# Token slots per expert round: 96 against 128 in a two-layer transformer with routed experts

### What is the reference?

```python
def moe_swiglu(h, w_router, w_gate, w_up, w_down):
    B, S, D = h.shape                                   # 1, 256, 1024
    hf = h.reshape(B * S, D)
    logits = (hf @ w_router).astype(jnp.float32)
    top_v, top_i = lax.top_k(logits, TOP_K)             # 2 of 8
    top_w = jax.nn.softmax(top_v, axis=-1)
    gates = jnp.sum(jax.nn.one_hot(top_i, N_EXPERTS, dtype=jnp.float32) * top_w[..., None], axis=1)
    out = jnp.zeros_like(hf)
    for e in range(N_EXPERTS):
        out = out + gates[:, e:e + 1] * swiglu(hf, w_gate[e], w_up[e], w_down[e])
    return out.reshape(B, S, D)
```

### Which lines change?

The slot tile of an expert becomes 128 wide instead of 96. Tiles, evictions, `pick`, the transposes and the stationary sides of the matmuls grow with it, partitions 96 to 127 are used too, and at most two rounds of turns are possible instead of three.

```diff
-SLOTS = 96
-ROUNDS_MAX = -(-SEQ // SLOTS)
...
-        hgT_hi = sb("hgT_hi", [P, KT, SLOTS], F32R, offset=o); o += KT * SLOTS * 4
-        hgT_lo = sb("hgT_lo", [P, KT, SLOTS], F32R, offset=o); o += KT * SLOTS * 4
+        hgT_hi = sb("hgT_hi", [P, KT, P], F32R, offset=o); o += KT * P * 4
+        hgT_lo = sb("hgT_lo", [P, KT, P], F32R, offset=o); o += KT * P * 4
...
-        mT_hi = sb("mT_hi", [P, 2 * SLOTS], F32R, offset=o); o += 2 * SLOTS * 4
-        mT_lo = sb("mT_lo", [P, 2 * SLOTS], F32R, offset=o); o += 2 * SLOTS * 4
-        pick = sb("pick", [P, NT, SLOTS], F32R, offset=at_ada)
+        mT_hi = sb("mT_hi", [P, FB], F32R, offset=o); o += FB * 4
+        mT_lo = sb("mT_lo", [P, FB], F32R, offset=o); o += FB * 4
+        pick = sb("pick", [P, NT, P], F32R, offset=at_ada)
...
-                                   bank[2 + half][:, 0:4 * SLOTS].rearrange("p (k n) -> p k n", k=4),
+                                   bank[2 + half][:, :].rearrange("p (k n) -> p k n", k=4),
...
-                    act.activation(m_silu[0:SLOTS, :], bank[4 + b % 2][0:SLOTS, 0:FB], ACT.Silu).then_inc(m_sl, 1)
+                    act.activation(m_silu[:, :], bank[4 + b % 2][:, 0:FB], ACT.Silu).then_inc(m_sl, 1)
...
-                    act.activation(mT_hi[:, :], bank[6][:, FB * (b % 2):FB * (b % 2) + 2 * SLOTS], ACT.Copy).then_inc(m_th, 1)
+                    act.activation(mT_hi[:, :], bank[6][:, FB * (b % 2):FB * (b % 2) + FB], ACT.Copy).then_inc(m_th, 1)
...
-            for again in range(1, ROUNDS_MAX):
-                then(dve.tensor_scalar(rounds_f[:, again:again + 1], most[:, 0:1], float(SLOTS * again), float(NE),
-                                       ALU.is_gt, ALU.mult))
-            then(dve.tensor_tensor(rounds_f[:, 0:1], rounds_f[:, 1:2], rounds_f[:, 2:3], ALU.add))
+            then(dve.tensor_scalar(rounds_f[:, :], most[:, :], float(P), float(NE), ALU.is_gt, ALU.mult))
...
-                                last = pe.matmul(dst[:, SLOTS * k:SLOTS * k + SLOTS], src[:, a, c0:c0 + P], pick[:, a, :],
+                                last = pe.matmul(dst[:, P * k:P * k + P], src[:, a, c0:c0 + P], pick[:, a, :],
...
-                        pe.matmul(dst, put[0:SLOTS, a, :], y_hi[0:SLOTS, cols], start=True, stop=False)
-                        last = pe.matmul(dst, put[0:SLOTS, a, :], y_lo[0:SLOTS, cols], start=False, stop=True)
+                        pe.matmul(dst, put[:, a, :], y_hi[:, cols], start=True, stop=False)
+                        last = pe.matmul(dst, put[:, a, :], y_lo[:, cols], start=False, stop=True)
...
-                                last = three(bank[4 + b % 2][0:SLOTS, :].rearrange("p (g n) -> p g n", g=2),
+                                last = three(bank[4 + b % 2][:, :].rearrange("p (g n) -> p g n", g=2),
                                              hgT_hi[:, k, :], hgT_lo[:, k, :], wh, wl, k == 0, k == KT - 1)
...
-                                c0 = FB * ((b - 1) % 2) + SLOTS * c
-                                last = pe.transpose(bank[6][:, c0:c0 + SLOTS], m_act[0:SLOTS, P * c:P * c + P],
-                                                    ident[0:SLOTS, 0:SLOTS])
+                                last = pe.transpose(bank[6][:, FB * ((b - 1) % 2) + P * c:FB * ((b - 1) % 2) + P * c + P],
+                                                    m_act[:, P * c:P * c + P], ident[:, :])
...
-                                last = three(bank[half][0:SLOTS, :], mT_hi[:, SLOTS * c:SLOTS * c + SLOTS],
-                                             mT_lo[:, SLOTS * c:SLOTS * c + SLOTS],
+                                last = three(bank[half][:, :], mT_hi[:, P * c:P * c + P], mT_lo[:, P * c:P * c + P],
                                              hi_of(s)[:, cols], lo_of(s)[:, cols],
```

More of the change, by code:

```diff
@@ L258, in trunk @@
         slot_gate = sb("slot_gate", [P, 1], offset=o); o += 32
-        slot_of = sb("slot_of", [P, NT, ROUNDS_MAX * NE + 1], offset=o); o += 224
-        gate_of = sb("gate_of", [P, NT, ROUNDS_MAX * NE + 1], offset=o); o += 224
+        slot_of = sb("slot_of", [P, NT, 2 * NE + 1], offset=o); o += 160
+        gate_of = sb("gate_of", [P, NT, 2 * NE + 1], offset=o); o += 160
         logit = sb("logit", [P, NT, NE], offset=o); o += 64
@@ L270, in trunk @@
         mask = sb("mask", [P, NT, NE], offset=o); o += 64
-        most = sb("most", [P, ROUNDS_MAX], offset=o); o += 32
-        rounds_f = sb("rounds_f", [P, ROUNDS_MAX], offset=o); o += 32
+        most = sb("most", [P, 1], offset=o); o += 32
+        rounds_f = sb("rounds_f", [P, 1], offset=o); o += 32
         rounds = sb("rounds", [P, 1], I32, offset=o); o += 32
@@ L537, in _ @@
             sp.wait_ge(rounds_done, 1)
-            n_turns = sp.value_load(rounds[0:1, 0:1], min_val=NE, max_val=ROUNDS_MAX * NE)
+            n_turns = sp.value_load(rounds[0:1, 0:1], min_val=NE, max_val=2 * NE)
             with sp.If(n_turns > NE):
-                with sp.Fori(NE, n_turns) as turn:
-                    load_expert(turn & (NE - 1), turn)
+                with sp.Fori(0, NE) as e:
+                    load_expert(e, e + NE)
             for a in range(NT):
@@ L953, in expert_out_hi @@
                 for half in range(2):
-                    act.activation(y_hi[0:SLOTS, CB * half:CB * half + CB], bank[half][0:SLOTS, :], ACT.Copy,
-                                   scale=slot_gate[0:SLOTS, 0:1]).then_inc(m_yh, 1)
+                    act.activation(y_hi[:, CB * half:CB * half + CB], bank[half][:, :], ACT.Copy,
+                                   scale=slot_gate[:, 0:1]).then_inc(m_yh, 1)
             then(act.activation(scratch[:, :], eps_col[:, :], ACT.Silu))
@@ L963, in _ @@
             act.wait_ge(rounds_done, 1)
-            n_turns = act.value_load(rounds[0:1, 0:1], min_val=NE, max_val=ROUNDS_MAX * NE)
+            n_turns = act.value_load(rounds[0:1, 0:1], min_val=NE, max_val=2 * NE)
             gathered_hi(0)
@@ L1001, in _ @@
                         act.wait_ge(pick_mm, i + 1)
-                        act.activation(put[0:SLOTS, :, :], bank[7][0:SLOTS, 0:2 * P].rearrange("p (a n) -> p a n", a=NT),
+                        act.activation(put[:, :, :], bank[7][:, 0:2 * P].rearrange("p (a n) -> p a n", a=NT),
                                        ACT.Copy).then_inc(put_done, 1)
-                        act.activation(slot_gate[0:SLOTS, :], bank[7][0:SLOTS, 2 * P:2 * P + 1], ACT.Copy).then_inc(put_done, 1)
+                        act.activation(slot_gate[:, :], bank[7][:, 2 * P:2 * P + 1], ACT.Copy).then_inc(put_done, 1)
                 silu_of(NBLK - 1)
@@ L1365, in _ @@
             then(dve.tensor_tensor(hit[:, :, :, :], hit[:, :, :, :], w12[:, :, :].unsqueeze(3).to_broadcast([P, NT, 2, NE]), ALU.mult))
-            then(dve.memset(gate_of[:, :, ROUNDS_MAX * NE:ROUNDS_MAX * NE + 1], 0.0))
-            for again in range(ROUNDS_MAX):
+            then(dve.memset(gate_of[:, :, 2 * NE:2 * NE + 1], 0.0))
+            for again in range(2):
                 then(dve.tensor_tensor(gate_of[:, :, NE * again:NE * again + NE], hit[:, :, 0, :], hit[:, :, 1, :], ALU.add))
-            then(dve.memset(slot_of[:, :, ROUNDS_MAX * NE:ROUNDS_MAX * NE + 1], -1.0))
+            then(dve.memset(slot_of[:, :, 2 * NE:2 * NE + 1], -1.0))
             dve.wait_ge(count_mm, 1)
@@ L1374, in _ @@
                                           scalar=1.0, in1=mask[:, :, :], op0=ALU.add, op1=ALU.mult))
-            for again in range(1, ROUNDS_MAX):
-                then(dve.tensor_scalar(slot_of[:, :, NE * again:NE * again + NE], slot_of[:, :, 0:NE],
-                                       -1.0 - SLOTS * again, None, ALU.add))
+            then(dve.tensor_scalar(slot_of[:, :, NE:2 * NE], slot_of[:, :, 0:NE], -1.0 - P, None, ALU.add))
             then(dve.tensor_scalar(slot_of[:, :, 0:NE], slot_of[:, :, 0:NE], -1.0, None, ALU.add))
@@ L1382, in make_pick @@
                 for a in range(NT):
-                    dve.tensor_scalar(pick[:, a, :], slot_no[:, 0:SLOTS], slot_of[:, a, i], None, ALU.is_equal)\
+                    dve.tensor_scalar(pick[:, a, :], slot_no[:, :], slot_of[:, a, i], None, ALU.is_equal)\
                        .then_inc(pick_done, 1)
@@ L1390, in gathered_lo @@
                     dve.tensor_copy(hgT_lo[:, 4 * half:4 * half + 4, :],
-                                    bank[(5, 7)[half]][:, 0:4 * SLOTS].rearrange("p (k n) -> p k n", k=4)).then_inc(ga_lo, 1)
+                                    bank[(5, 7)[half]][:, :].rearrange("p (k n) -> p k n", k=4)).then_inc(ga_lo, 1)
             def expert_out_lo(turn):
@@ L1396, in expert_out_lo @@
                     dve.wait_ge(m_yh, turn * 2 + (half + 1))
-                    dve.scalar_tensor_tensor(out=y_lo[0:SLOTS, CB * half:CB * half + CB], in0=bank[half][0:SLOTS, :],
-                                             scalar=slot_gate[0:SLOTS, 0:1], in1=y_hi[0:SLOTS, CB * half:CB * half + CB].bitcast(F32),
```

(25 more changed lines are left out.)

### What did one profiled run look like?

One profiled execution on the slowest core, in us unless ns is written; L12 is line 12 of the kernel. 1 busy time (PEld: TensorE's weight loads), 2 busy tenths in 40 slices (PEclk: granted clock), 3 DMA queues, 4 the chain that ended last, 5 costly groups with the idle time before them and its releaser, 6 DMA issues.

```text
span 1382.8 us, 18387 instructions
## 1 busy us (share of the span) xinstructions
PE 1288.2 (93%) x5861; PEld 946.2 (68%) x5861; DVE 1141.8 (83%) x1412; ACT 839.4 (61%) x1199; POOL 119.3 (9%) x109
## 2 busy tenths in 40 slices
PE   5798879999979879999999999999999999999995
PEld 2566658888867667667777677677667677677764
DVE  2998688888558876898898998998997998998986
ACT  2344544444435453677776777777776776776774
POOL 3223021211013303000000000000000000000000
PEclk8999999999999998999999999999999999999998
DMA  9995447989728624599999999999999999999960
GB/s 294 388 386 182 152 168 245 312 295 339 242 90 273 222 92 137 191 366 341 332 366 340 329 368 340 332 369 334 334 342 345 347 345 344 351 341 329 366 227 30
DMA packets 275083, 398.41 MB, mean 288 GB/s; under 512 B 6356, under 2 KB 209116, under 8 KB 275044
## 3 DMA queue, kind: packets, MB, share of 16 engines
q1 hardware_dynamic: 273732, 393.82, 83.3%
q0 software_dynamic: 1312, 4.11, 1.1%
HBM read 396.85 MB, written 1.05 MB: 288 GB/s over the span
## 4 chain that ended last, share of the span: by engine, by line
PE 75%; DVE 15%; issue 4%; ACT 3%; SPq 1%; DMA 1%; POOL 1%; DVEq 0%; POOLq 0%; ACTq 0%
PE bank L1478 22%; PE bank L1479 22%; PE bank L1480 22%; DVE ada_acc L1081 5%; DVE w_lo L1027 4%; PE bank L1779 2%; DVE more_lo L1027 1%; SPq L515 1%; DMA raw<-in_w_ada 1%; PE bank L1832 1%; DVE h_tok L1106 1%; PE bank L1513 1%; ACT w_hi L711 1%; PE bank L1793 1%; PE bank L1794 1%
## 5 line engine op out<-in xcount | busy, mean ns | idle before, releaser
L1027 DVE TENSOR_TENSOR w_lo<-raw,w_hi 128x1024 fp32r<-128x1024 f32 x386 | 478.4, 1244 | 77.3 <-ACT w_hi L711 75.0
L711 ACT ACTIVATE w_hi<-raw 128x1024 fp32r<-128x1024 f32 x386 | 402.4, 1052 | 109.3 <-PE bank L1480 105.1
L1027 DVE TENSOR_TENSOR more_lo<-raw,more_hi 128x1024 fp32r<-128x1024 f32 x264 | 308.3, 1218 | 0.0
L711 ACT ACTIVATE more_hi<-raw 128x1024 fp32r<-128x1024 f32 x264 | 259.9, 1047 | 0.5
L1478 PE MATMUL bank<-w_hi,hT_hi 128*128 128x512 f32 x400 | 163.5, 409 | 29.4 <-DVE w_lo L1027 26.0
L1479 PE MATMUL bank<-w_hi,hT_lo 128*128 128x512 f32 x400 | 159.4, 399 | 0.0
L1480 PE MATMUL bank<-w_lo,hT_hi 128*128 128x512 f32 x400 | 159.4, 398 | 0.0
L1478 PE MATMUL bank<-more_hi,hgT_hi 128*96 128x512 f32 x368 | 150.6, 409 | 1.8 <-DVE more_lo L1027 1.8
L1479 PE MATMUL bank<-more_hi,hgT_lo 128*96 128x512 f32 x368 | 146.2, 397 | 0.0
L1480 PE MATMUL bank<-more_lo,hgT_hi 128*96 128x512 f32 x368 | 145.1, 394 | 0.0
L1081 DVE SCALAR_TENSOR_TENSOR ada_acc<-raw,silu_c,ada_acc 128x512 f32<-128x512 f32 x152 | 124.0, 816 | 13.9 <-DMA raw<-in_w_ada 7.5
(11 more groups left out here) (239 smaller groups left out, 1822.6 us busy)
## 6 DMA issues: line engine op xcount, KB each, us to landing
raw<-in_moe_w_gate SPq DMA_DIRECT2D x88, 1024.0 KB, 6.7
raw<-in_moe_w_up SPq DMA_DIRECT2D x88, 1024.0 KB, 9.1
raw<-in_moe_w_down SPq DMA_DIRECT2D x88, 1024.0 KB, 6.5
raw<-in_w_ada SPq DMA_DIRECT2D x48, 1024.0 KB, 11.0
raw<-in_w_in SPq DMA_DIRECT2D x20, 1024.0 KB, 12.5
raw<-in_ffn_w_gate SPq DMA_DIRECT2D x11, 1024.0 KB, 5.5
raw<-in_ffn_w_up SPq DMA_DIRECT2D x11, 1024.0 KB, 8.1
raw<-in_ffn_w_down SPq DMA_DIRECT2D x11, 1024.0 KB, 11.2
```

The lines of the kernel that those rows point to most:

```text
L711: act.activation(like(hi_of(s)), src, ACT.Copy).then_inc(hi_done, 1)
L1027: dve.tensor_tensor(like(lo_of(s)), src, like(hi_of(s).bitcast(F32)), ALU.subtract).then_inc(split_done, 1)
```

### What were the times without the change?

| | us |
|---|---|
| median of three runs | 1387.78 (1384.52 to 1390.87) |
| the profiled execution's own time | 1384.52 |
| its span in the profile | 1382.8 |
| PE (TensorE matmuls) busy | 1288.2 (93%) |
| DVE (VectorE) busy | 1141.8 (83%) |
| ACT (ScalarE) busy | 839.4 (61%) |
| loads of moe_w_gate, moe_w_up, moe_w_down | 88 each, 1 MB a load |

### What happened to the run time?

Change in run time: +0.51%.

The changed kernel took 1393.28 us (median of five runs, 1392.97 to 1395.87) against 1387.78 us before (five runs, 1384.52 to 1390.87): 1.0051 times as long, with a 95% interval of 1.003 to 1.0073, so slower by 5.5 us. Seven more runs of it gave 1395.66 us against 1387.23 us: 1.0073 (1.0045 to 1.01), 8.4 us more. Four further runs beside the first five took 1393.08 to 1400.49 us. Both intervals lie above 1, so the changed kernel is slower, by half a per cent or a little more, and by clearly less than the 14 us forecast.

The account below looks back on a forecast made before the run. TensorE was taken to bound the expert turns. Matmuls 8.9, transposes 4.4, gathers about 3 and end evictions under 1 us sum to 16, less overlap: 1387.8 + 14 = 1402 us, range 1391 to 1408.

Parts of the forecast that it names:

- the 14 us forecast: Whole kernel: a sum of 16 us, less a little for overlap, added to 1387.8 us to give 1402 us.
- the time ahead of the expert turns: Before about 560 us: the change was said to act in the expert turns, about 560 to 1360 us.
- Main cause of the measured slowdown: Eight expert turns: TensorE, busy 198.8 of 200 us, sets the pace and gets the added work; other engines have room.
- The price of a wider matmul: Expert matmuls, stationary side 96 to 128 columns: 2.8 ns each, 3,168 matmuls, 8.9 us more.
- The transposes: Hidden tile in the expert turns: a pair goes from 0.17 to 0.22 us, 88 pairs, 4.4 us more.
- The gathers and the ends: Gathers, 128 moving columns: 3.5 us, about 3 counting; evictions before the first turn and behind the last: under 1 us.
- The rival that I had named: Expert turns: 2.8 ns belong to the dense stage, gathers hide; some 4 us remain, 1392 us; chance of same 0.19.

### Why the prediction missed: right place, wrong sizes, and a spread ahead of it

The forecast was 14 us more. The first comparison measured 5.5 us more and the second 8.4 us, while the traces show 10.5 us more in the expert turns. The steps that failed are sizes in the forecast sum: the gathers and the evictions at its ends, put at about 4 us together, cost nothing, and the time ahead of the expert turns, taken as fixed, differs by up to 5 us from trace to trace, as much as the first measured difference.

**Main cause of the measured slowdown: right in kind.** In the expert turns TensorE sets the pace, and the wider slot tile makes its instructions longer. The steady turn grew from 100.33 to 101.77 us, eight turns by 10.6 us in the traces, and with only the matmuls' stationary side put back from 128 to 96 columns the turn fell to 99.97 us. The number of turns stayed eight, and PE stayed busy for 198.8 of 200 us, so the wider evictions made it wait no more than before.

**The price of a wider matmul: the net was nearly right, from a wrong picture.** In the kernel before I read 0.2335 us a matmul at 128 columns (in the dense layer) and 0.2307 at 96 (in the expert turns) and took the 2.8 ns for the width, 8.9 us in all. The runs show two effects against each other. At equal spacing of the tiles in memory the width costs 4.5 ns a matmul (turns of 101.77 and 99.97 us, 396 matmuls). The 96-column tiles before the change, packed 96 elements apart, were themselves slow: spacing them 128 apart, which also moved the tiles behind them, made the turn 0.84 us shorter (100.33 to 99.49 us), 2.1 ns a matmul. The changed kernel gets rid of that. Net 2.4 ns, 7.7 us over eight turns. Whether the distance or the starting places of the tiles matter is open.

The Trainium skill's page "TensorE: Matmul & The Clock Gate", in its section "LDWEIGHTS (loading the stationary operand)", has the load take columns / 1.2 ns, by which I estimate 107 ns for 128 columns and 80 ns for 96. The traces agree with the difference of 27 ns but not with the sizes: a load takes 188 ns against about 162 ns. By its section "Back-to-back issue gap" an isolated matmul of 512 columns has a gap of 512 / 2.4 + 2.5 = 216 ns, and a stream of loads and matmuls about 131 ns a matmul. The traces here show 228 to 233 ns, and a step that grows with the stationary width though loads and matmuls overlap. The measurement decides.

**The transposes: half of the forecast, or nearly all of it.** I counted 4.4 us (0.05 us for each of 88 pairs). From the spaced 96-slot kernel (99.49 us) to the one that has wide transposes, gathers and evictions with 96-column matmuls (99.97 us) the turn grows by 0.48 us, 3.8 us over eight. Beside 128-wide matmuls, putting the transposes back gave only 0.26 us a turn, 2.1 us over eight: the matmul behind the pair then takes 0.26 us instead of 0.24.

**The gathers and the ends: wrong.** I gave the gathers 3.5 us, of which 3 were to count, for 128 moving columns instead of 96, by analogy with a transpose. The 12 ns used for that do not follow from the two times named with them, 0.085 and 0.109 us, which are 24 ns apart; but either size is wrong. 32 gather matmuls took 3.54 us before and 3.52 us after: nothing. The step of 0.11 us is the same with 96 and with 128 moving columns; their stationary tile was 128 x 128 all along and its load took 192 ns in both kernels. That this unchanged load sets the step is only argued; no run changed it. The evictions at the two ends, put at under 1 us, cost nothing that the traces show either: from the last gather to the end it is 24.0 us before (1382.8 less 1358.84) and 23.9 us after (1398.0 less 1374.09).

The terms 7.7 and 3.8 us add to 11.5 us, eight times the 1.44 us. They must, since they are differences along one path from the old kernel to the new one; along the other, with the transposes made wide last (a turn of 101.51 us with all else wide), they are 9.4 and 2.1 us. The wider gathers and evictions are in the second term on the first path and in the first term on the other. The first turn grew by only 0.5 us, since it spent less time at the lower clock in the second trace, so all eight grew by 10.6 us. The expert part was forecast at 14 to 16 us and measured at 10.5.

**The rival that I had named**, that the width costs the matmuls nothing and the wider gathers hide, for 1392 us, came near in its number. The gathers do cost nothing, yet not because something hides them: they did not grow. The width costs 4.5 ns a matmul. That its number fits is luck.

**The rest of the miss: the time ahead of the experts was taken as fixed.** The medians differed by only 5.5 us in the first comparison. The table sets the traces' part from the first gather to the end beside the medians, each as a difference from the kernel before:

| kernel | expert part, trace | median of its comparison | time ahead of the experts in its trace |
|---|---|---|---|
| before | 828.4 | | 554.4 |
| changed | +10.5 | +5.5 (5 runs against 5) | 559.1 |
| changed, again | +10.7 | +8.4 (7 against 18) | 556.9 |
| changed, transposes at 96 | +8.5 | +7.1 (10 against 19) | 559.4 |
| changed, matmuls at 96 | -3.8 | -3.8 (10 against 18) | 559.7 |
| before, tiles spaced 128 apart | -4.4 | -5.6 (10 against 19) | 554.8 |

Three of the five agree within 1.5 us; the two comparisons of the changed kernel itself fall short by 5 and 2 us. What lies ahead of the experts is the same computation in all of them, but for a few short routing operations on VectorE, and still took 554.4 to 559.7 us. Between the traces of the unchanged kernel and the first of the changed one, 3.7 of the 4.6 us come from a stretch of attention that ran at the upper clock level in one and at the lower in the other: eight of its matmuls take 0.86 us or 1.58 us. The unchanged kernel's own 18 runs reach from 1382.92 us, at a mean granted clock of 0.977, to 1392.85 us, at 0.969. The shortest of 16 runs of the changed kernel, 1392.97 us, is 10.05 us above the shortest of 42 of the unchanged one, 1382.92 us: close to the 10.5 us of the expert part, though each is a single run. With one expert turn instead of eight the 128-slot kernel was 4.4 us slower, not faster, so no shorter front of the changed kernel hid the cost. As a ratio, 10.5 us is 1.0076: just outside the first interval (1.003 to 1.0073) and inside the second (1.0045 to 1.01). That chance made the 5.5 us is the likeliest reading, but it is argued and not shown: timed runs leave no trace by stage, so a real part of 1 or 2 us in it stays open.

### What carries over to other kernels?

Where TensorE is full, price a wider stationary tile by the step from start to start, and check that the two steps compared differ in width alone: here the placing of the tiles in memory moved the step as well, and spacing the 96-column tiles 128 elements apart made the old kernel itself 5.6 us faster (0.9964, interval 0.9944 to 0.9983). Compare two kernels by stages that repeat to a tenth of a microsecond, and look for stages whose time varies by the clock: here the time ahead of the experts ranged over 5 us in six traces, which medians of five runs did not average out.

### What did the runs show of the hardware?

- 96-column stationary float32r tiles that start every 384 bytes cost 0.2307 us a matmul over 27 steps, those that start every 512 bytes 0.2285 us, and 128-column tiles at 512 bytes 0.2333 us, all with 512 moving columns at the full granted clock.
- A load of a stationary tile takes about 162 ns at 96 columns and 188 ns at 128.
- A gather matmul with a 128 x 128 stationary tile takes 0.11 us with 96 or with 128 moving columns.
- The same stretch of attention, after the same waits, ran at the upper clock level in one execution and at the lower in another (0.86 and 1.58 us for eight matmuls).
